# Sample queries spread by one float32r product of a stacked high and low part

## The diff under test

The queries of the 8 samples are copied five times side by side before they are transposed, so that the transposes write 40 rows: five copies of the 8 queries. The copy out of PSUM into float32r `q_split` rounds all 40 rows; VectorE then replaces rows 32 to 39 by what the rounding lost. `sel` becomes float32r with 40 rows: ones in row b and in row 32 + b (rows between are zero). One float32r product per half then sums the high and the low part of query b onto all partitions. `q_copies` is new on ScalarE at i = 8; TensorE's wait for the eviction of tile 7 moves to ScalarE, and TensorE waits for the copy instead; ScalarE writes a second part of `sel` at i = 4.

```diff
+LO_ROW = 32
+QROWS = LO_ROW + NSAMP
-        sel = over("sel", "tbuf", 0, [NSAMP, NSAMP, P])
+        sel = over("sel", "tbuf", 0, [QROWS, NSAMP, P], F32R)
+        q_split = over("q_split", "vts", 0, [QROWS, D], F32R)
+        q_copies = over("q_copies", "gbuf", 0, [P, DC, QROWS // NSAMP, NSAMP])
...
                 if i == DC:
-                    pe.wait_ge(bank_read, t0 + DC)
+                    pe.wait_ge(q_repeated, 1)
...
                     for c in range(DC):
-                        pe.transpose(QB[0:NSAMP, c // 4, c % 4 * P:(c % 4 + 1) * P], feat[:, c, SEQ:TOK],
-                                     ident[:, :]).then_inc(q_turned, 1)
+                        pe.transpose(QB[0:QROWS, c // 4, c % 4 * P:(c % 4 + 1) * P],
+                                     q_copies[:, c, :, :].rearrange("p r b -> p (r b)"), ident[:, :])\
+                            .then_inc(q_turned, 1)
                 if i in SPREAD_AT:
                     b = SPREAD_AT[i]
-                    pe.wait_ge(q_copied, 2)
-                    pe.wait_ge(sel_made, 1)
+                    pe.wait_ge(q_lowered, 2)
+                    pe.wait_ge(sel_made, 2)
                     need(pe, q_ready, b)
                     for e in range(2):
-                        mm = pe.matmul(QB[:, e, :], sel[:, b, :], vts[:, e * 512:(e + 1) * 512], start=True,
+                        mm = pe.matmul(QB[:, e, :], sel[:, b, :], q_split[:, e * 512:(e + 1) * 512], start=True,
...
                 if i == 5:
                     vector_rows(dve)
+                if i == DC:
+                    for e in range(2):
+                        dve.wait_ge(q_copied, e + 1)
+                        low = q_split[LO_ROW:QROWS, e * 512:(e + 1) * 512]
+                        dve.tensor_tensor(low, QB[LO_ROW:QROWS, e, :], low.bitcast(F32), ALU.subtract)\
+                            .then_inc(q_lowered, 1)
...
                 if i == 4:
-                    act.activation(sel[:, :, :], ident[0:NSAMP, 0:NSAMP].unsqueeze(2)
+                    act.activation(sel[:, :, :], ident[0:QROWS, 0:NSAMP].unsqueeze(2)
+                                   .broadcast_to([QROWS, NSAMP, P]), ACT.Copy).then_inc(sel_made, 1)
+                    act.wait_ge(sel_made, 1)
+                    act.activation(sel[LO_ROW:QROWS, :, :], ident[LO_ROW:QROWS, LO_ROW:QROWS].unsqueeze(2)
                                    .broadcast_to([NSAMP, NSAMP, P]), ACT.Copy).then_inc(sel_made, 1)
                 if i == DC:
+                    act.wait_ge(bank_read, t0 + DC)
+                    act.activation(q_copies[:, :, :, :], feat[:, 0:DC, SEQ:TOK].unsqueeze(2)
+                                   .broadcast_to([P, DC, QROWS // NSAMP, NSAMP]), ACT.Copy)\
+                        .then_inc(q_repeated, 1)
                     for e in range(2):
                         act.wait_ge(q_turned, 4 * e + 4)
-                        act.activation(vts[:, e * 4 * P:(e + 1) * 4 * P], QB[0:NSAMP, e, :], ACT.Copy)\
+                        act.activation(q_split[:, e * 4 * P:(e + 1) * 4 * P], QB[0:QROWS, e, :], ACT.Copy)\
                             .then_inc(q_copied, 1)
```

More of the change, by code:

```diff
@@ L364, in build @@
         q_copied = sem("q_copied")
+        q_lowered = sem("q_lowered")
+        q_repeated = sem("q_repeated")
         keys_landed = [sem(f"keys_landed{s}") for s in range(PAGE_SLOTS)]
```

## The program it belongs to

```python
qs, kn, vn = moba_qkv(hs, w_in_c[j])
os_ = moba_attention(qs, gather_paged(cache_k[j], page_table, kn, pad),
                     gather_paged(cache_v[j], page_table, vn, pad), pos_s, rel_bias)
# within: logits = einsum('bqhd,bhqtsd->bhqts', qc, ksel) * Dh ** -0.5 + bias
```

## Baseline

| | |
|---|---|
| runs of the kernel | 1586.09, 1589.76, 1590.5 us; median 1589.76 |
| profiled execution | 1590.64 us, span 1588.5 us, mean granted clock 0.991 |
| busy, share of the span | PE 97%, PEld 94%, DVE 66%, ACT 51%, POOL 7% |
| DMA | 292.66 MB, mean 184 GB/s |
| L2085, the spreads | 32 records, the first at 822.7, the last at 880.6 us |

### Its profile

How to read it: one execution, slowest core, us unless ns; L and a number is a source line. 1 busy time by engine, 2 the same in 40 slices (tenths; PEclk the granted TensorE clock), 3 DMA queues, 4 the chain that set the end, 5 groups by cost and what they waited for, 6 DMA issues and landing times.

```text
span 1588.5 us, 32321 instructions
## 1 busy us (share of the span) xinstructions
PE 1547.8 (97%) x12500; PEld 1500.9 (94%) x12500; DVE 1051.0 (66%) x1636; ACT 804.4 (51%) x1296; POOL 103.9 (7%) x137
## 2 busy tenths in 40 slices
PE   7999999999999999999999799999999999999998
PEld 5999999999998899999998579999999999999998
DVE  4578856666567567785568757666567786576654
ACT  5566545444453456564445555444465754454442
POOL 1000011000220000000210000000110001200000
PEclk9999999999999999999999899999999999999999
DMA  5444455555555347986597625554555445555552
GB/s 193 157 162 136 160 186 178 183 177 175 186 179 184 117 135 264 307 275 199 188 322 269 220 82 184 185 185 158 188 194 165 146 156 167 185 186 182 177 176 102
DMA packets 268085, 292.66 MB, mean 184 GB/s; under 512 B 6068, under 2 KB 260404, under 8 KB 267982
## 3 DMA queue, kind: packets, MB, share of 16 engines
q1 hardware_dynamic: 264860, 283.32, 54.0%
q0 software_dynamic: 2544, 7.83, 1.4%
q10 hardware_dynamic: 578, 0.08, 0.0%
HBM read 282.99 MB, written 8.22 MB: 183 GB/s over the span
## 4 chain that ended last, share of the span: by engine, by line
PE 91%; DVE 4%; ACT 3%; issue 1%; DMA 1%; SPq 0%; DVEq 0%; ACTq 0%
PE banks L498 27%; PE banks L500 27%; PE banks L502 27%; ACT whi L464 1%; PE banks L965 1%; PE banks L2085 1%; DVE wlo L472 1%; PE banks L1449 1%; PE banks L956 1%; PE banks L519 1%; PE banks L2219 0%; DMA raw<-in_w_in_a 0%; PE banks L2256 0%; DVE xl L620 0%; DMA xin<-in_x_sample 0%
## 5 line engine op out<-in xcount | busy, mean ns | idle before, releaser
L464 ACT ACTIVATE whi<-raw 128x1024 fp32r<-128x1024 f32 (+1 forms) x480 | 500.6, 1044 | 622.5 <-PE banks L502 531.7
L472 DVE TENSOR_TENSOR wlo<-raw,whi 128x1024 fp32r<-128x1024 f32 (+1 forms) x480 | 582.2, 1215 | 337.0 <-ACT whi L464 336.6
L498 PE MATMUL banks<-xh,whi 128*128 128x264 f32 x2560 | 741.0, 289 | 1.9 <-DVE xl L620 1.1
L500 PE MATMUL banks<-xl,whi 128*128 128x264 f32 x2560 | 727.1, 284 | 0.0
L502 PE MATMUL banks<-xh,wlo 128*128 128x264 f32 x2560 | 726.4, 284 | 0.0
L498 PEld LDWEIGHTS banks<-xh,whi 128*128 128x128 f32 x2560 | 484.1, 189 | 5.6 <-issue 2.3
L500 PEld LDWEIGHTS banks<-xl,whi 128*128 128x128 f32 x2560 | 484.5, 189 | 0.7 <-issue 0.5
L502 PEld LDWEIGHTS banks<-xh,wlo 128*128 128x128 f32 x2560 | 481.7, 188 | 0.0
L498 PE MATMUL banks<-acth,whi 128*128 128x264 f32 x1216 | 346.2, 285 | 1.5 <-DVE actl L1707 1.5
L500 PE MATMUL banks<-actl,whi 128*128 128x264 f32 x1216 | 345.5, 284 | 0.0
L502 PE MATMUL banks<-acth,wlo 128*128 128x264 f32 x1216 | 345.0, 284 | 0.0
(11 more groups left out here) (325 smaller groups left out, 1069.2 us busy)
## 6 DMA issues: line engine op xcount, KB each, us to landing
raw<-in_w_up SPq DMA_DIRECT2D x88, 1024.0 KB, 5.0
raw<-in_w_in_a SPq DMA_DIRECT2D x48, 1024.0 KB, 5.0
raw<-in_w_down SPq DMA_DIRECT2D x32, 1024.0 KB, 5.1
raw<-in_w_out_a SPq DMA_DIRECT2D x24, 1024.0 KB, 5.0
raw<-in_w_down SPq DMA_DIRECT2D x16, 768.0 KB, 4.3
raw<-in_w_in_b SPq DMA_DIRECT2D x12, 1024.0 KB, 5.2
raw<-in_w_in_c SPq DMA_DIRECT2D x12, 1024.0 KB, 5.4
states<-in_state_gla SPq DMA_DIRECT2D x8, 512.0 KB, 6.3
```

The costliest lines, as they stand in the source:

```text
L464: act.activation(whi[:, slot, 0:k, side], raw[:, slot, 0:k, side], ACT.Copy)\
L472: dve.tensor_tensor(wlo[:, slot, 0:k, side], raw[:, slot, 0:k, side], whi[:, slot, 0:k, side].bitcast(F32), ALU.subtract)\
L498: pe.matmul(bank[:, 0:TOK], whi[:, slot, c, side], rh[:, c0 + c, :], start=(c0 + c == 0), stop=False)
L500: pe.matmul(bank[:, 0:TOK], whi[:, slot, c, side], rl[:, c0 + c, :], start=False, stop=False)
```

## Expected

TensorE was taken to bound the kernel, VectorE close behind. The profiled 1590.64 us less 6.0 (7.7 from the earlier hand-over minus 1.7 for half clock) gave 1584.6, at the median 1583.8; range 1580.2 to 1589.

## Measured

Change in run time: -0.57%.

The changed kernel took 1580.11 us (median of 5 runs, 1579.61 to 1583.79) against 1590.5 us of the kernel before in the same job: ratio 0.9943, 95% interval 0.993 to 0.9956, that is 7.0 to 11.1 us faster. A second job gave 1582.46 us and a ratio of 0.9948 (0.9934 to 0.9961). The profiled execution took 1579.61 us, its span is 1577.8 us, mean clock 0.993.

A forecast was written before the change was run, and what follows sets the result against it.

The forecast's parts named there:

- The bound and the hand-over: In pe_heads TensorE binds, VectorE close behind; afterwards VectorE's 56.1 us of work sets the first logit, 7.7 us earlier.
- The float32r product: In the spreads on TensorE, a pair takes 0.47 us instead of 1.91: 1.44 a group, 11.5 us in all.
- Rival 3: On TensorE, a 0.19 us load before each of 16 products; gain 5.7 us, 1584.1 or 1585.8 us; chance 0.07.
- Rival 4: In the spreads, the 40-row product keeps the float32 pace, so the kernel is slower, 1594.3 us; chance 0.09.
- The wait at tile 8: TensorE's transposes wait for ScalarE's copy behind its high split: a stall of 2.8 us, bounds 2.6 and 3.5.
- the signal: Between the end of ScalarE's copy and TensorE's transposes at tile 8, a term of 0.06 us.
- The subtractions: Two on VectorE, 0.7 us each, end about 1.4 us before TensorE ends tile 9, so they are hidden.
- The clock: After the new TensorE gap at tile 8 the clock halves for 3.3 us, costing 1.7 us; chance 0.42.
- the clock held: A rival: no half clock after the gap at tile 8, the whole 7.7 us gained, 1582.1 us; chance 0.32.
- rival 2: Weight DMAs bind in the stage: landings over 8.4 us take 4 us back, 1587.8 us; chance 0.10.
- signs of being wrong: VectorE waiting over 0.7 us per pair for ScalarE's split, ScalarE waiting for weights, or the next stage over 2 us longer.
- The sum: Whole kernel: 1583.8 us at the median, with everything behind the first logit shifted whole.

The follow-up runs named there:

- half-sums kernel: The changed kernel with half of every key sum (8 of 16 heads) left out on VectorE; executed once, 1578.75 us.
- float32 kernel: The changed kernel with sel and q_split float32 again, the new wait and copies kept; ratio to the kernel before 1.0014.
- longer wait: The changed kernel with two further ScalarE copies of 1024 elements ahead of q_copies; executed once, 1585.70 us.
- high part only: The kernel before with float32r spreads of 8 rows, the queries' low part left out, no added copy, wait or subtraction; ratio 0.9938.
- copy early: The changed kernel with q_copies issued ahead of ScalarE's high split of tile 8; ratio to the kernel before 0.9947, in a second run 0.9945 (1581.48 us).
- wait only: The kernel before with the transposes at tile 8 waiting for a ScalarE copy of the queries, spreads still float32; ratio 1.0028.

## Looking back

### Why the prediction was right, and where it was not

- **The bound and the hand-over**: right. VectorE took over from its first key product to the first logit, 57.0 us against the 56.1 laid end to end. Of the 0.9 between them, 0.43 is the one marked wait, and about 0.36 stands at tiles 10 and 11, where the key products start 4.04 us apart (823.93, 827.97, 832.01) and not 3.86: there VectorE still waited a little for ScalarE's split. The half-sums kernel shows that TensorE stands right behind.
- **The float32r product**: the right mechanism, mis-sized. 0.66 us a pair, not 0.47, so 1.25 and not 1.44 a group, 10.0 and not 11.5 us on TensorE. It cost nothing in the sum because VectorE binds. That a pair takes more than its share by columns I had not foreseen. Rival 3 (loads in line) would have made it 0.47 + 2 x 0.19 = 0.85; the measured value lies between. In the profile after the second product of the pair at 840.12 starts 0.34 behind the first and the next instruction 0.32 behind the second, so each product takes about 0.1 more than its columns; the load for the second ends 0.04 ahead of it, which fits a load partly in line. That is not shown: no run varies the loads, and the cause of the 0.19 stays open. Rival 4 (no gain in pace) is out.
- **The wait at tile 8**: right in place, counted whole, and mis-sized: 1.87 and 1.57 us in brackets, 2.03 and 1.73 counted as the prediction counts, from where the transposes began without a gap, instead of 2.8. The reason is that ScalarE's split began 0.56 us after that point and not 1.24, since its weights had landed sooner; in the second profile it did not wait for them at all, only for TensorE's tile 8. The copy took 0.45 (0.42 forecast), and the transposes began 0.05 behind it (0.06 forecast for the signal, a term for which the prediction names no row). The subtractions were hidden by 1.42 us (1.4 forecast).
- **The clock**: the branch that I chose as likelier, and on which the forecast of 1583.8 rests, did not come in either profile of the changed kernel, nor in the half-sums kernel (gap 1.57). It came in the float32 kernel at a gap of 1.84 and in the longer wait, so the length of the gap does not decide it, and which branch a run takes was luck as far as these rows go. Its price, 1.7 forecast, measured 1.6 and 1.3. With the clock held, the forecast was 7.7 us; the stage gave 7.4 and 7.7. That closeness is partly luck: two sizes that were off offset each other. Counted from the last `xl`, the first key product came 1.44 us later than before (2.04 forecast), and what follows took 56.99 us (56.1 forecast).
- **The weights (rival 2)**: a small part of it is there, and with it one of the signs of being wrong, ScalarE waiting for weights within the stage:

```profile
863.34 1.06 ACT L470 ACTIVATE whi<-raw 128x1024 fp32r<-128x1024 f32 x1 [2.36 <-DMA raw<-in_w_out_c]
```

  This piece, the first of `in_w_out_c`, landed 8.7 us after its issue. The same piece took 6.6 to 6.8 in the three kernels with float32 spreads and 7.7 to 9.5 in the seven profiles with float32r. Rival 2 put VectorE's limit at a landing of 8.4 us, and so it came: no wait on VectorE at 7.7 and 8.2 (high part only, longer wait), 0.27 at 8.5 and 0.43 at 8.7 (the two profiles of the changed kernel), 0.57 at 8.9 and 1.31 at 9.5 (copy early). Half sums, whose VectorE waits all along, is left out.
- **The sum**: 1583.8 forecast, 1580.11 and 1582.46 measured. What comes behind the first logit moved whole, to 0.1 us. The measured gains of 7.0 to 11.1 and 6.2 to 10.5 us hold the stage's 7.4 to 7.7. The profiled execution, 1579.61, lies 3.4 us below what the stage explains: that is luck with the clock ahead of the stage.

### What to carry to other kernels

When one engine is full and the next is at nine tenths in the same stretch, lay the second engine's work end to end from its first input: that length, not the time taken from the first engine, is what a cut there can give. An operand prepared by another engine should be issued ahead of that engine's next wait for a DMA, not behind it; here the order of two instructions on ScalarE was worth 0.9 to 2.0 us of the stage. A gain of half a percent is better read from two marks around the edited stage than from the whole time, in which unchanged code moved by 4 us.

### What the runs showed of the hardware that I had not expected

- A pair of float32r products of 512 columns between float32r tiles and float32 transposes takes 0.65 to 0.66 us, with 8 or with 40 rows; by columns alone I estimated 0.47 from the earlier trace rows.
- Gaps of nearly the same length at the same place differ in the clock: 1.57, 1.87 and 2.42 us at tile 8 left it at 1.00 (2.4 GHz), 1.84 was followed by 0.50 (1.2 GHz) for about 3.4 us. The same holds in code that is the same: the gap near 486 us was 2.34 before and after, and the clock held; it was 2.35 in the second profile of the changed kernel, and the clock fell.
- Such stretches of half clock account for much of the difference in where the stage starts, in code that is the same: it started at 787.95 us with none ahead of it (wait only), 788.93 and 790.57 with one (after, high part only), 791.01 to 792.17 with two (six profiles), 792.30 with three (before). Single waits, like that for GpSimd at 454, are another part.
- The same weight transfer of 1 MB, the first of `in_w_out_c`, took 6.6 to 6.8 us to land in the kernels with float32 spreads and 7.7 to 9.5 in those with float32r, where the tiles ahead of it follow each other faster. That the denser traffic does it is argued, not shown (DMA share 0.81 and 0.97 after, 0.66 and 0.94 before, in the windows above and in the earlier trace rows).
